# One decoder layer on one core: another order for the loads, transposes and sine of the first chunk

### Which function is being tuned?

```
h    = rms_norm(x, norm_gain)              # x is 256 x 2048
proj = h @ w_in                            # 2048 x about 13,400 columns, in chunks
qi   = rope(proj[index queries])           # 1,024 columns and one key of 64: the first three chunks
qa, ka, qb, kb = rope(rms_norm(..., gains))  # eight chunks of 512
...                                        # top-k selection, attention, gates
y    = (sigmoid(ma) * (a @ w_o_a) + sigmoid(mb) * (b @ w_o_b)) @ w_out
out  = x + y
```

### Which lines change?

On SyncE, the five input parts stand ahead of pieces 0 to 4, one each; positions and frequencies come behind piece 2 with a semaphore of their own, `phases_landed`; the nine constant rows come one each behind pieces 8 to 16 (chunk 1 and the first of chunk 2). GpSimd's angles wait for `phases_landed`; its large table products wait for the nine rows. On TensorE, step 1 of the transposes stands inside unit 0 behind the high x high matmuls, step 2 in the middle of unit 1, step 3 ahead of unit 2, steps 4 and 5 ahead of unit 3, steps 6 and 7 ahead of unit 4; the wait for `hT_lo` moves behind the first two matmuls of a unit. VectorE makes `hT_hi` of step 0; ScalarE starts with `make_hi(0)` and then does `x_hi(u + 1)` behind `make_hi(u)`. Sine and cosine move from chunk 1 to the place behind `make_hi` number 8.

```
@@ -201,6 +201,7 @@
         x_landed = [sem(f"x_landed_{i}") for i in range(len(X_CUTS) - 1)]
+        phases_landed = sem("phases_landed")
         consts_landed = sem("consts_landed")
         gain_landed = sem("gain_landed")
         raw_landed = [sem(f"raw_landed_{i}") for i in range(RING)]
@@ -262,22 +263,23 @@
             for i in range(CK):
-                if i <= 3:
+                if i < len(X_CUTS) - 1:
                     load_x(i)
-                if i == 3:
-                    load_x(4)
-                if i == 4:
+                load(i % RING, i, w_in, 2 * i, COL["qi"], IDX_W[0])
+                if i == 2:
                     sp.dma_start(pos_i[:, :], positions[0].rearrange("(r p) -> p r", p=P),
-                                  allow_slow_non_contiguous=True).then_inc(consts_landed, 16)
-                    sp.dma_start(freq, inv_freq[0].partition_broadcast(P)).then_inc(consts_landed, 16)
-                    for j, row in enumerate((a_q_gain, a_k_gain, b_q_gain, b_k_gain)):
-                        sp.dma_start(gains[:, j], row[0].partition_broadcast(P)).then_inc(consts_landed, 16)
-                    for j, row in enumerate((lambda_q1, lambda_k1, lambda_q2, lambda_k2)):
-                        sp.dma_start(lams[:, j], row[0].partition_broadcast(P)).then_inc(consts_landed, 16)
-                    sp.dma_start(sub_gain[:, :], b_subln_gain[0].partition_broadcast(P)).then_inc(consts_landed, 16)
-                load(i % RING, i, w_in, 2 * i, COL["qi"], IDX_W[0])
-            load_chunk(1, COL["qi"] + IDX_W[0], IDX_W[1])
-            load_chunk(2, COL["qi"] + IDX_W[0] + IDX_W[1], IDX_W[2])
+                                 allow_slow_non_contiguous=True).then_inc(phases_landed, 16)
+                    sp.dma_start(freq, inv_freq[0].partition_broadcast(P)).then_inc(phases_landed, 16)
+
+            rows = [(gains[:, j], row) for j, row in enumerate((a_q_gain, a_k_gain, b_q_gain, b_k_gain))]
+            rows += [(lams[:, j], row) for j, row in enumerate((lambda_q1, lambda_k1, lambda_q2, lambda_k2))]
+            rows += [(sub_gain[:, :], b_subln_gain)]
+            for c, col in ((1, COL["qi"] + IDX_W[0]), (2, COL["qi"] + IDX_W[0] + IDX_W[1])):
+                for i in range(CK):
+                    load(i % RING, c * CK + i, w_in, 2 * i, col, IDX_W[c])
+                    if CK * (c - 1) + i < len(rows):
+                        to, row = rows[CK * (c - 1) + i]
+                        sp.dma_start(to, row[0].partition_broadcast(P)).then_inc(consts_landed, 16)
             with sp.Fori(0, 2) as branch:
                 with sp.Fori(0, 4) as n:
                     load_chunk(C_QK + branch * 4 + n, branch * COL["qb"] + n * CW)
@@ -343,7 +345,7 @@
                 return tt(out, mean, half[:, 0:width], ALU.pow)
-            pool.wait_ge(consts_landed, 11 * 16)
+            pool.wait_ge(phases_landed, 2 * 16)
             mark(nc.gpsimd.tensor_copy(pos_f[:, :], pos_i[:, :]))
             settle()
             for r in range(RT):
@@ -380,6 +382,7 @@
                     nc.gpsimd.tensor_copy(tab_ci[:, r, half_b], c_r[:, 0:64:2]).then_inc(index_tables_ready, 1)
                     nc.gpsimd.tensor_copy(tab_si[:, r, half_b], s_r[b][:, 0:64:2]).then_inc(index_tables_ready, 1)
             half_shape = [P, 4, HD // 2]
+            pool.wait_ge(consts_landed, 9 * 16)
             for r, (c_r, *s_r) in enumerate(rows):
                 for b in range(2):
                     half_b, other = slice(b * 64, b * 64 + 64), slice(64 - b * 64, 128 - b * 64)
@@ -401,7 +404,7 @@
         def _(pe):
             mm = nc.tensor.matmul
-            def unit(u, slot, k0, s_hi, s_lo, bank, first, last, width=CW, rows_done=None):
+            def unit(u, slot, k0, s_hi, s_lo, bank, first, last, width=CW, rows_done=None, split=None, halfway=None):
                 w_hi, w_lo = (t[:, slot, :, 0:width] for t in (hi, lo))
                 pe.wait_ge(lo_ready, u + 1)
@@ -412,8 +415,12 @@
                     a_hi = s_hi[:, k0 + j, r * P:(r + 1) * P]
                     a_lo = s_lo[:, k0 + j, r * P:(r + 1) * P]
                     o = ps[:, bank + r, 0:width]
+                    if halfway is not None and (j, r) == (1, 0):
+                        transpose_x(halfway)
                     mm(o, a_hi, w_hi[:, j], start=first and j == 0, stop=False)
                     mm(o, a_hi, w_lo[:, j], start=False, stop=False)
+                    if split is not None and (j, r) == (0, 0):
+                        pe.wait_ge(split_lo, split)
                     ins = mm(o, a_lo, w_hi[:, j], start=False, stop=last and j == 1)
                     if rows_done is not None and j == 1 and r == 0:
                         ins.then_inc(rows_done, 1)
@@ -424,6 +431,9 @@
                 tiles = [(j, r) for j in range(2) for r in range(RT)]
                 for parts, operand, part in ((hi_ready, hT_hi, hi), (hi_ready, hT_lo, hi), (lo_ready, hT_hi, lo)):
                     pe.wait_ge(parts, 1)
+                    if operand is hT_lo:
+                        transpose_x(1)
+                        pe.wait_ge(split_lo, 1)
                     for j, r in tiles:
                         ins = mm(ps[:, chunk_bank(0) + r, 0:IDX_W[0]], operand[:, j, r * P:(r + 1) * P],
                                  part[:, 0, j, 0:IDX_W[0]], start=part is hi and operand is hT_hi and j == 0,
@@ -433,10 +443,14 @@
             def w_in_unit(c, i, bank, width=CW):
                 if isinstance(c, int) and c == 0:
-                    pe.wait_ge(split_lo, i + 1)
                     if i == 0:
+                        pe.wait_ge(split_hi, 1)
                         first_unit()
                         return
+                    pe.wait_ge(split_hi, i + 1)
+                    unit(i, i % RING, 2 * i, hT_hi, hT_lo, bank, False, i == CK - 1, width,
+                         split=i + 1, halfway=2 if i == 1 else None)
+                    return
                 if i == 0 and (not isinstance(c, int) or c >= 2):
                     pe.wait_ge(chunk_out, c - 1)
                 unit(c * CK + i, i % RING, 2 * i, hT_hi, hT_lo, bank, i == 0, i == CK - 1, width)
@@ -484,13 +498,12 @@
             transpose_x(0)
-            transpose_x(1)
             warm_up(WARM_UP[1])
             for c in range(C_QK + 2):
                 for i in range(CK):
-                    if c == 0 and i in (1, 2, 3):
-                        transpose_x(2 * i)
-                        transpose_x(2 * i + 1)
+                    if c == 0:
+                        for t in {2: (3,), 3: (4, 5), 4: (6, 7)}.get(i, ()):
+                            transpose_x(t)
                     if c == 1 and i == 0:
                         pe.wait_ge(gainT_ready, 1)
                     if c == 1 and i == 6:
@@ -712,9 +725,16 @@
                 ins.then_inc(qkT_ready, 1)
             for u in range(CK):
-                x_hi(u)
                 make_hi(u, u % RING, u // RING, IDX_W[0])
+                if u == 0:
+                    act.wait_ge(split_hi, 1)
+                if u + 1 < CK:
+                    x_hi(u + 1)
             for i in range(4, CK):
+                if i == 5:
+                    act.wait_ge(reduced, 1)
+                    activation(sin_t, ang, ACT.Sin).then_inc(sin_ready, 1)
+                    activation(cos_t, absr, ACT.Sin, scale=-1.0, bias=HALF_PI).then_inc(sin_ready, 1)
                 if i in (4, 6):
                     r = (i - 4) // 2
@@ -725,10 +745,6 @@
                 make_hi_ahead(0, i)
             for c in range(1, C_QK + 2):
                 for i in range(CK):
-                    if c == 1 and i == 1:
-                        act.wait_ge(reduced, 1)
-                        activation(sin_t, ang, ACT.Sin).then_inc(sin_ready, 1)
-                        activation(cos_t, absr, ACT.Sin, scale=-1.0, bias=HALF_PI).then_inc(sin_ready, 1)
                     if i == 0:
                         if c == 1:
                             act.wait_ge(rstd_ready, 1)
@@ -934,6 +950,11 @@
                 if step == 1:
                     rope_sum(IDX_BLOCKS[n] * P)
+            dve.wait_ge(gainT_ready, 1)
+            dve.wait_ge(split_T, 1)
+            for b in range(2):
+                ins = ts(hT_hi[:, b, :], ps[:, 4, b * S:(b + 1) * S], gainT[:, b:b + 1], None, ALU.mult)
+            ins.then_inc(split_hi, 1)
             for u in range(CK):
                 x_lo(u)
                 make_lo(u, u % RING, IDX_W[0])
@@ -943,7 +964,7 @@
                 for i in range(CK):
                     if c == 4 and i == 4:
-                        dve.wait_ge(consts_landed, 11 * 16)
+                        dve.wait_ge(consts_landed, 9 * 16)
                         mark(tt(lam_prod[:, 0], lams[:, 0], lams[:, 1], ALU.mult))
                         mark(tt(lam_prod[:, 1], lams[:, 2], lams[:, 3], ALU.mult))
                         settle()
```

26 lines of the change are left out of this document (17 added, 9 removed).

### What does the profiler show before the change?

The page is one execution under the profiler, slowest core; times in us unless marked ns, Lnnn a source line. Parts: engine busy times, 40 slices in busy tenths (PEclk is TensorE's granted clock), DMA queues, the critical chain, the costliest instruction groups (busy, mean ns, idle before and its releaser), DMA issues.

```text
span 824.7 us, 10806 instructions
## 1 busy us (share of the span) xinstructions
PE 810.5 (98%) x3791; PEld 680.4 (83%) x3791; DVE 468.6 (57%) x640; ACT 412.4 (50%) x639; POOL 42.1 (5%) x69
## 2 busy tenths in 40 slices
PE   8789999999999999999999999999999999999998
PEld 8779888888888888888888888888888888888886
DVE  3566476666655555558654645554555565665542
ACT  4735555556555444445566445555466444434341
POOL 0450000000000000000000000000000000000000
PEclk9889999999999999999999999999999999999999
DMA  6737665655556665556555555556565755555553
GB/s 222 219 110 233 193 187 179 198 175 172 184 188 187 180 195 179 178 179 189 177 155 169 179 163 170 167 162 183 161 181 178 288 187 187 185 186 183 202 185 121
DMA packets 80679, 150.79 MB, mean 183 GB/s; under 512 B 5232, under 2 KB 13056, under 8 KB 80384
## 3 DMA queue, kind: packets, MB, share of 16 engines
q1 hardware_dynamic: 80608, 150.26, 57.5%
q10 hardware_dynamic: 32, 0.01, 0.0%
HBM read 148.15 MB, written 2.10 MB: 182 GB/s over the span
## 4 chain that ended last, share of the span: by engine, by line
PE 95%; SPq 1%; DMA 1%; DVE 1%; ACT 0%; POOL 0%; issue 0%; ACTq 0%
PE ps L415 30%; PE ps L417 30%; PE ps L416 30%; DMA raw<-in_w_in 1%; PE ps L452 1%; PE ps L463 1%; PE ps L529 1%; PE ps L535 1%; PE ps L528 0%; PE ps L544 0%; PE ps L543 0%; PE ps L542 0%; PE ps L521 0%; DVE swapped L896 0%; SPq L250 0%; PE ps L518 0%
## 5 line engine op out<-in xcount | busy, mean ns | idle before, releaser
L876 DVE TENSOR_TENSOR lo<-raw,hi 128x1024 fp32r<-128x1024 f32 (+2 forms) x280 | 336.0, 1203 | 331.0 <-ACT hi L656 330.8
L656 ACT ACTIVATE hi<-raw 128x1024 fp32r<-128x1024 f32 (+2 forms) x280 | 289.8, 1038 | 377.7 <-PE ps L417 368.4
L415 PE MATMUL ps<-hi,hT_hi 128*128 128x512 f32 (+2 forms) x988 | 389.1, 394 | 4.6 <-DVE lo L876 4.6
L417 PE MATMUL ps<-hi,hT_lo 128*128 128x512 f32 (+2 forms) x988 | 381.7, 386 | 0.0
L416 PE MATMUL ps<-lo,hT_hi 128*128 128x512 f32 (+2 forms) x988 | 381.2, 386 | 0.0
L415 PEld LDWEIGHTS ps<-hi,hT_hi 128*128 128x128 f32 x988 | 187.3, 190 | 39.4 <-issue 6.3
L417 PEld LDWEIGHTS ps<-hi,hT_lo 128*128 128x128 f32 x988 | 186.9, 189 | 35.8
L416 PEld LDWEIGHTS ps<-lo,hT_hi 128*128 128x128 f32 x988 | 187.3, 190 | 33.8
L415 PE MATMUL ps<-hi,ogT_hi 128*128 128x512 f32 x128 | 50.4, 394 | 0.0
L417 PE MATMUL ps<-hi,ogT_lo 128*128 128x512 f32 x128 | 49.9, 390 | 0.0
L416 PE MATMUL ps<-lo,ogT_hi 128*128 128x512 f32 x128 | 49.8, 389 | 0.0
(11 more groups left out here) (127 smaller groups left out, 385.7 us busy)
## 6 DMA issues: line engine op xcount, KB each, us to landing
raw<-in_w_in SPq DMA_DIRECT2D x192, 512.0 KB, 3.6
raw<-in_w_out SPq DMA_DIRECT2D x32, 512.0 KB, 3.5
raw<-in_w_o_a SPq DMA_DIRECT2D x16, 512.0 KB, 3.7
raw<-in_w_o_b SPq DMA_DIRECT2D x16, 512.0 KB, 3.5
raw<-in_w_in SPq DMA_DIRECT2D x16, 384.0 KB, 4.7
raw<-in_w_in SPq DMA_DIRECT2D x8, 336.0 KB, 3.1
g<-in_x SPq DMA_DIRECT2D x1, 2048.0 KB, 9.7
m<-in_x SPq DMA_DIRECT2D x3, 512.0 KB, 7.7
```

The lines of the kernel that those rows point to most:

```text
L415: mm(o, a_hi, w_hi[:, j], start=first and j == 0, stop=False)
L417: ins = mm(o, a_lo, w_hi[:, j], start=False, stop=last and j == 1)
L656: activation(hi[:, slot, :, 0:width], raw[:, slot, :, 0:width], ACT.Copy).then_inc(hi_ready, 1)
L876: tt(lo[:, slot, :, 0:width], raw[:, slot, :, 0:width], hi[:, slot, :, 0:width].bitcast(F32), ALU.subtract).then_inc(lo_ready, 1)
```

### What were the times without the change?

| | |
|---|---|
| runs | 824.49, 824.98, 826.5 us; median 824.98 |
| the profiled execution | 826.45 us |
| its span, first to last instruction | 824.7 us |
| TensorE busy | 810.5 us, 98% of the span |
| VectorE, ScalarE, GpSimd busy | 468.6, 412.4, 42.1 us |
| mean granted TensorE clock | 0.992 |

### What was expected?

Two TensorE waits, with half-clock matmuls behind them, were taken as the bound. Gains of 4.5 and 5.4, say 10.0 us, took the profiled 826.45 to 816.5; the median, 1.5 lower, gave 815.0, range 812.5 to 821.0.

### Did it help?

Change in run time: -1.2%.

The changed kernel took 815.34 us (median of 4; 815.13 to 815.54) against 824.93 for the kernel before: 0.9876 of it, with a 95% interval of 0.9863 to 0.9888. Forecast were 815.0 and a range of 812.5 to 821.0. The profiled execution took 815.13 us with a span of 813.3.

What follows compares the result with a forecast made beforehand.

Steps and rivals of the forecast that it cites:

- last row landed: Last constant row, issued behind piece 16 at about 38.5, lands near 42.2; GpSimd makes the large tables from then.
- low part 15: VectorE at chunk 0's rotation: this weight part runs beside GpSimd's large tables and takes 1.4 us.
- from the end of unit 13 to the transposes: TensorE's wait for the first rotated chunk: 1.2 us instead of 4.28, with full clock after it.
- The first wait: TensorE's 4.6 us wait for a weight's low part in chunk 0: gone with its lost speed, 4.5 us won net.
- the chain ahead of units 1 and 2: Chunk 0: late transposed input, then ScalarE's input and weight and VectorE's two parts, 2.7 us from transposes to low part.
- The second wait: TensorE's 4.1 us wait for the first rotated chunk: shortened by keeping large tables off the products, 5.4 us won.
- rival (a): First rotation: GpSimd's large tables fall on all of it again, wait 4.5 us, clock falls, 820.7 us; chance 0.15.
- the 1.5 us: Whole run: median of before lies 1.5 us under its profiled execution, so 816.5 becomes 815.0.
- The gaps: TensorE ahead of units 1 and 2: about 1.35 us each, too short to bring half speed.
- rival (c): Chunk 0's first half: gaps of 1.2 and 1.35 us keep the clock low, 2.8 us lost, 817.8; chance 0.12.
- The rows: DMA queue: nine constant rows, one behind each piece of chunk 1 and chunk 2's first, 1.0 us each.
- The early sine: ScalarE in chunk 0: the wait for angles is over near 28.5; table load 1.28 us, two sines 0.2 each.

Runs made afterwards that it cites:

- late rise: Execution, no edit, with unit 0 at about half rate (1.65 us for four matmuls); the changed kernel's such profile took 816.64 us.
- early rise: Execution, no edit, with unit 0's four matmuls at about full rate (0.94 us in the changed kernel); its such profile took 815.13 us.
- The loads alone: Kernel before with only the change's load order and GpSimd's two semaphore waits; transposes, weight order and sine as before; 815.06 us, 0.986.
- The order of before in chunk 0: Changed kernel with chunk 0's earlier order on TensorE, ScalarE and VectorE (transposes ahead of units, input before weight); 810.85 us, 0.9823.
- the held tables: Changed kernel with GpSimd's large table products waiting until the first rotation has been summed; 814.88 us, 0.9867.
- the earlier place: Changed kernel with the first rotation on VectorE behind the low part of unit 13 instead of unit 14; 813.98 us, 0.9858.
- the late sine with the tables held back: Changed kernel with sine and cosine back in chunk 1 and GpSimd's large tables waiting for the first rotation's sum; 814.57 us, 0.9857.
- The kernel before once more: Kernel before, no edit, one more profiled execution; 825.41 us.
- the changed kernel with the late sine: Changed kernel with sine and cosine back in chunk 1 behind its first weight part; 818.68 us, 0.9905.

### Why was the prediction right?

The number was right to 0.3 us, and its steps can be checked one by one. They were worked out on a profile of before with a late rise, so the changed kernel with a late rise is the one to hold against them.

| step of the prediction | forecast | measured, late rise | measured, early rise (first profile) |
|---|---|---|---|
| unit 1 starts | 12.5 | 12.52 | 11.30 |
| unit 2 starts | 17.05 | 17.03 | 15.81 |
| chunk 0 ends (unit 8 starts) | 31.55 | 31.41 | 30.17 |
| angles done | 21 | 20.5 | 19.7 |
| products of the first rotation | 2.0 | 2.0 | 2.0 |
| products end | 42.4 | 42.9 | 41.3 |
| last row landed | 42.2 | 43.5 | 41.9 |
| low part 15 | 1.4, beside the large tables | 0.96, ahead of them | 0.96, ahead of them |
| sum beside the large tables | 1.4 | 1.48 | 1.49 |
| from the end of unit 13 to the transposes | 1.2 | 1.49 (43.89 to 45.38) | 1.26 (42.65 to 43.91) |

**The first wait** went with the loads, and 2.9 us of it came back as the chain ahead of units 1 and 2. The loads alone show the first; which of their moves did it, the constants behind or the input parts spread, was not tested apart. The order of before in chunk 0, with the same loads, measures the second by itself: with a late rise it ends chunk 0 at 28.47, the changed kernel at 31.41, 2.9 apart. The prediction took this as the price of a step and did not ask whether the step earns it; the runs say it does not: the loads alone (0.986 of before) give as much as the whole change (0.9876, 0.9882). (It says 2.7 us for the chain and then adds 2.6; measured are 2.6, from 9.76 to 12.37.)

**The second wait** was shorter because the rotation's products no longer had GpSimd's large tables beside them, not because the tables of the rotation came earlier. That was argued from two rows before. The loads alone (large tables on the rotation, 4.2 us and a wait of 3.0), the held tables (wait halved) and the earlier place (wait gone) show the one half; the late sine with the tables held back (small tables 0.7 us late, wait 0.4) shows the other. The rule that the prediction took from the Trainium skill, "SBUF — State Buffer", section "Who interferes with whom", that a VectorE instruction with two SBUF inputs and a GpSimd instruction that reads SBUF shut each other out, fits: the sum takes 0.95 us alone and 1.48 beside the tables, 0.95 again when they are held back. In the first profile GpSimd's product ends at 42.95 and the sum, begun at 42.28, at 43.77, 0.8 us later, as if it had waited.

**What agrees by luck.** Two misses at the rotation cancel: the products ended 0.5 us later than forecast, but the last row landed 1.3 later, and so low part 15 took 0.96 and not the 1.4 that the sum had charged. By the forecast's own times the tables began before the products' end; measured, they began 0.6 to 0.7 us behind it. In the two profiles it is this margin that kept rival (a) away; in the loads alone there was none, and (a) came. And the median: the prediction took off the 1.5 us by which the median of before lay under its profiled execution. In the kernel before a difference of that kind arose behind the two waits (section "The kernel before once more"), which the change shortens; in the changed kernel it goes with the rise. That the same 1.5 fits is chance; on profiles of the same rise, 816.5 was forecast and 816.64 measured.

**The gaps** of 1.3 to 1.4 us did not bring the clock down: rival (c) did not come.

**The rows** cost no more than 1.1 us each, about what seven rows had shown. Too small was the time to landing with a row ahead: 3.8 to 4.8 us were said, and piece 14 took 4.0 but piece 15 took 6.1:

```profile
raw<-in_w_in SPq DMA_DIRECT2D x1, 384.0 KB, 6.1
```

It did not move the sum, since VectorE was at the products until 41.3 and started low part 15 at 41.40.

**The early sine** was given no gain of its own. With the tables held back it has none (0.9867 with it, 0.9857 without). With the tables free it shifts where they fall: the changed kernel with the late sine spreads from 813.83 to 821.34, and in the order of before the early sine goes with 4.2 us less. The prediction had no term for that.

### What carries over to other kernels?

Ask of each wait what it would be if its releaser came at once: here the rotation stood behind other work of VectorE, and half of what was left of its wait was what GpSimd did meanwhile. Work that is only needed later and slows an engine on the critical path can be held back by a semaphore; left to the landing of a load, its place hangs on a margin of some tenths of a microsecond. When an order is changed to shorten a start, look for the longest chain of handovers in the new order; work that can be done before the late input arrives goes first. Small loads that read one row for all partitions belong between large ones only as far as the queue has time left, and that time can be worked out from the landings.

### What was not expected?

TensorE first ran at its full rate from about 5.5 to 7 us in some executions and from about 10.5 in others, with the same kernel and the same work ahead of it (first four matmuls of unit 0 0.94 to 0.97 or 1.65 us). The windows of these first microseconds say 1.00 in both, so this stands on the durations of the matmuls alone. The two profiles of the changed kernel are 1.5 us apart by that. What decides it is open. And SyncE's issue of a row, 0.47 us in the changed kernel, took up to 3.18 us in the run with each row twice, where pieces land 8 to 9 us after their issue:

```profile
38.25 0.66 SPq L283 DMA_DIRECT2D v<-in_lambda_k  x1
...
41.80 3.18 SPq L285 DMA_DIRECT2D m<-in_b_subln_gain  x1
```
